# An encoder step on eight cores: order of weight splits, bank additions and gating on VectorE and ScalarE

## The edit

In both down projections only units up to `last_part(d) + 4` are split ahead of the addition of d, the rest behind it. In the attention output projection the pace is one unit for every two d in place of two for each d, and three more units (up to `U_WO + 8`) are split during the last pair of heads. In the first steps of the up projections a new `Ffn.ahead` caps how far ahead splits run. In the gMLP the splits of the output weights begin ahead of the v norm and go on beside the u part, gating is done in thirds, and each addition of the output projection stands ahead of one split. Two blocks of small matmuls on TensorE come one k later. No arithmetic on the data is altered.

```diff
--- before.py
+++ after.py
@@ -65,6 +65,7 @@
 DOWN_PARTS = [(0, 8), (8, 16), (16, FT)]
 
 DOWN_FIRST = 3
+DOWN_LEAD = 4
 DOWN_ORDER = [(d, part) for d in range(DOWN_FIRST) for part in range(2)] + [(d, 2) for d in range(DOWN_FIRST)] + [
     (d, part) for d in range(DOWN_FIRST, KT) for part in range(3)]
 RING_A, RING_B = 3, 9
@@ -752,6 +753,8 @@
             exponentials(act, 4 * p + 1)
             if more:
                 proj_high(act, p + 1, 0)
+            else:
+                splits.up_to(U_WO + 3)
             copy_turned(act, 4 * p)
             if more:
                 splits.up_to(U_KQ + 2 * p + 4)
@@ -764,14 +767,14 @@
                 splits.up_to(U_KQ + 2 * p + 5)
                 exponentials(act, 4 * p + 2)
             else:
-                splits.up_to(U_WO + 3)
+                splits.up_to(U_WO + 4)
             exponentials(act, 4 * p + 3)
             if more:
                 proj_high(act, p + 1, 2)
             else:
-                splits.up_to(U_WO + 4)
+                splits.up_to(U_WO + 7)
             copy_turned(act, 4 * p + 2)
-        splits.up_to(U_WO + 6)
+        splits.up_to(U_WO + 8)
         attended_high(act, PAIRS - 1)
 
     def maxima(dve, m):
@@ -851,7 +856,7 @@
             if more:
                 proj_low(dve, p + 1, 2)
                 splits.up_to(U_KQ + 2 * p + 5)
-        splits.up_to(U_WO + 5)
+        splits.up_to(U_WO + 8)
         attended_low(dve, PAIRS - 1)
 
 
@@ -1133,6 +1138,10 @@
                     norm_out.sums_beside(pe, d)
             norm_out.last_sums(pe)
 
+        def ahead(self, j):
+
+            return min(ahead(self.up0 + 2 * j + 1), self.up0 + 6 + 3 * j)
+
         def parts(self, j):
 
             return 1 if whole(self.up0 + 2 * j + 1) else 2
@@ -1150,7 +1159,7 @@
                         act.wait_ge(up_sum, c - 1)
                     act.activation(a_low[:, c % 2, :k, :n], self.up_psum(j, n, 2 * n)[:, :k, :], ACT.Copy)\
                         .then_inc(up_low, 1)
-                    splits.up_to(ahead(self.up0 + 2 * j + 1))
+                    splits.up_to(self.ahead(j))
                 if 2 <= j <= FT + 1:
                     c2 = c - 2
                     act.wait_ge(conv0, 2 * c2 + 1)
@@ -1175,9 +1184,10 @@
                     act.activation(act_hl[:, j - 3, 0, :m], prod[:, c3 % 2, :m], ACT.Copy).then_inc(act_hi, 1)
                     act.activation(act_b[:, j - 3, :m], prod[:, c3 % 2, :m], ACT.Copy).then_inc(act_bf, 1)
             for d in range(KT):
-                splits.up_to(ahead(self.down0 + last_part(d)))
+                splits.up_to(self.down0 + last_part(d) + DOWN_LEAD)
                 if d:
                     norm_out.act_beside(act, d - 1)
+                splits.up_to(ahead(self.down0 + last_part(d)))
             norm_out.act_after(act)
 
         def dve(self, dve, splits, norm_out):
@@ -1258,7 +1269,8 @@
         pool.dma_start(v_gain[:, :], a["v_gain"]).then_inc(g_in, 16)
 
     TRIPLES = ((0, 3), (3, 6), (6, KT))
-    GO_EARLY = 2
+    GO_BESIDE = 3
+    GO_EARLY = 5
     U_BANKS = (4, 5, 6, 0, 1, 2, 3, 4)
 
     def gmlp_pe(pe, norm_v, norm_u, norm_out):
@@ -1277,8 +1289,8 @@
                     mm = pe.matmul(out, h_b[:, k, tok], w_lo[s][:, cols], start=False, stop=k == KT - 1)
                     if i == 1 and half == 1:
                         mm.then_inc(unit_used, 1)
-                    if k < 4:
-                        norm_v.one_sum(pe, 4 * k + 2 * i + half)
+                    if 1 <= k < 5:
+                        norm_v.one_sum(pe, 4 * (k - 1) + 2 * i + half)
             if k in (1, 2):
                 c0, rows = TOKENS[k - 1]
                 if k == 2:
@@ -1296,7 +1308,7 @@
                         pe.matmul(out, x_tok[:, 0, d * P:(d + 1) * P], pick[:, 0, :], start=True, stop=False)
                         mm = pe.matmul(out, x_tok[:CK, 1, d * P:(d + 1) * P], pick[:CK, 1, :], start=False, stop=True)
                     mm.then_inc(xt_turned, 1)
-            if k == 5:
+            if k == 6:
                 pe.wait_ge(n_root, norm_v.nth + 1)
                 norm_u.sums(pe)
         for d in range(KT):
@@ -1364,6 +1376,7 @@
             for half in range(2):
                 act.activation(v[:rows, i, half * BANK:(half + 1) * BANK], psum[:rows, 2 * i + half, :], ACT.Gelu,
                                scale=tok_rs[:rows, i:i + 1]).then_inc(gv_gelu, 1)
+        splits.up_to(U_GO + 1)
         act.wait_ge(gv_sq, 2)
         for i, (c0, rows) in enumerate(TOKENS):
             act.activation(v_rs[:rows, i:i + 1], v_rs[:rows, i:i + 1], ACT.Sqrt, scale=1.0 / D, bias=eps_col[:rows, :])\
@@ -1373,9 +1386,10 @@
         for d in range(KT):
             act.wait_ge(unit_used, U_GU + d + 1)
             act.activation(u[:, d, :], psum[:, U_BANKS[d], :N1], ACT.Copy).then_inc(gu_a, 1)
-        splits.up_to(U_GO + GO_EARLY)
+            splits.up_to(U_GO + 1 + min(d + 1, GO_BESIDE))
         act.wait_ge(gu_scaled, KT)
         act.activation(u[:, :, :], u[:, :, :], ACT.Gelu).then_inc(gu_gelu, 1)
+        splits.up_to(U_GO + GO_EARLY)
         act.wait_ge(gv_done, 2)
         act.dma_start(a["gv_out"], v[:DEC, 1, :]).then_inc(gv_stored, 16)
         for d in range(KT):
@@ -1383,10 +1397,14 @@
             act.activation(h1_hl[:, d, 0, :], u[:, d, :], ACT.Copy).then_inc(gs_hi, 1)
             act.activation(h1_b[:, d, :], u[:, d, :], ACT.Copy).then_inc(gs_b, 1)
         for d in range(KT):
-            splits.up_to(ahead(U_GO + d))
             if d:
                 norm_out.act_beside(act, d - 1)
+            splits.up_to(U_GO + GO_EARLY + 1 + d)
         norm_out.act_after(act)
+
+    def gated_low(dve, d):
+        dve.wait_ge(gs_hi, d + 1)
+        dve.tensor_tensor(h1_hl[:, d, 1, :], u[:, d, :], h1_hl[:, d, 0, :], ALU.subtract).then_inc(gs_lo, 1)
 
     def gmlp_dve(dve, splits, norm_v, norm_u, norm_out):
         splits.up_to(ahead(U_GV + 4))
@@ -1420,23 +1439,24 @@
             dve.tensor_tensor(u[:, d, :], u[:, d, :], psum[:, U_BANKS[d], N1:2 * N1], ALU.add).then_inc(gu_sum, 1)
             dve.wait_ge(gu_sum, d + 1)
             dve.tensor_tensor(u[:, d, :], u[:, d, :], rs[:, :N1], ALU.mult).then_inc(gu_scaled, 1)
+            splits.up_to(U_GO + 1 + min(d + 1, GO_BESIDE))
         for i, (lo, hi) in enumerate(TRIPLES):
-            splits.up_to(U_GO + min(2 * i + 1, GO_EARLY))
             dve.wait_ge(mix_mm, 2 * (i + 1))
             dve.tensor_tensor(mix_bias[:, lo:hi, :], psum[:, 5 + i, :N1 * (hi - lo)].rearrange("p (d n) -> p d n", n=N1),
                               mix_bias[:, lo:hi, :], ALU.add).then_inc(mixed, 1)
-        for d in range(KT + 1):
-            if d < KT:
-                dve.wait_ge(mixed, d // 3 + 1)
+            if i == 0:
                 dve.wait_ge(gu_gelu, 1)
+            dve.wait_ge(mixed, i + 1)
+            for d in range(lo, hi):
                 dve.tensor_tensor(u[:, d, :], u[:, d, :], mix_bias[:, d, :], ALU.mult).then_inc(gated, 1)
-            if d:
-                dve.wait_ge(gs_hi, d)
-                dve.tensor_tensor(h1_hl[:, d - 1, 1, :], u[:, d - 1, :], h1_hl[:, d - 1, 0, :], ALU.subtract)\
-                    .then_inc(gs_lo, 1)
+                if d > lo:
+                    gated_low(dve, d - 1)
+            if i == 0:
+                splits.up_to(U_GO + GO_EARLY)
+            gated_low(dve, hi - 1)
         for d in range(KT):
-            splits.up_to(ahead(U_GO + d))
             add_out(dve, x1[:, d, :], slice(0, N1), d % 4, N1, U_GO + d, go_part, go_out, d + 1)
+            splits.up_to(U_GO + GO_EARLY + 1 + d)
             norm_out.dve_beside(dve, d)
         norm_out.dve_after(dve)
 
@@ -1493,9 +1513,9 @@
         act.wait_ge(k_stored, 16 * PAIRS)
         act.wait_ge(v_stored, 16)
         for d in range(KT):
-            splits.up_to(min(ahead(U_WO + d), U_WO + 6 + WO_PACE * d))
             if d:
                 norm0.act_beside(act, d - 1)
+            splits.up_to(U_WO + 9 + d // WO_PACE)
         norm0.act_after(act)
         ffn0.act(act, splits, norm_v)
         gmlp_act(act, splits, norm_v, norm_u, norm1)
@@ -1520,7 +1540,8 @@
         dve.wait_ge(k_stored, 16 * PAIRS)
         dve.wait_ge(v_stored, 16)
         for d in range(KT):
-            splits.up_to(min(ahead(U_WO + d), U_WO + 6 + WO_PACE * d))
+            if d:
+                splits.up_to(U_WO + 9 + (d - 1) // WO_PACE)
             add_out(dve, x0[:, d, :], slice(0, N0), WO_BANKS[d], N0, U_WO + d, wo_part, wo_out, d + 1)
             norm0.dve_beside(dve, d)
         norm0.dve_after(dve)
```

## The computation

```python
D_MODEL, SEQ, DEC_SEQ, PAST_LEN, CHUNK = 1024, 1024, 32, 256, 64
N_HEADS, HEAD_DIM, D_FF, MLP_BLOCK, N_GROUPS = 16, 64, 2816, 128, 16

def rms_norm(x, g):
    return x * lax.rsqrt(jnp.mean(x * x, axis=-1, keepdims=True) + EPS) * g

def band_attn_prompt(h, w_qkv, table, w_o):      # each 64-chunk sees 9 chunks of keys
    ...
    s = jnp.einsum('bqhd,bkhd->bhqk', q_c, k_c) * scale + bias
    p = jax.nn.softmax(jnp.where(valid, s, NEG), axis=-1)
    ...
    return o @ w_o, k[:, S - keep:], v[:, S - keep:]

def gmlp_proj(h, w_in, v_gain):
    z = jax.nn.gelu(h @ w_in, approximate=False)
    u, v = jnp.split(z, 2, axis=-1)
    return u, rms_norm(v, v_gain)

def gmlp_prompt(h, w_in, v_gain, w_s, b_s, w_out):
    ...
    mixed = jnp.einsum('gpq,bnqgd->bnpgd', ws, vb) + b_s.T[None, None, :, :, None]
    return (u * mixed.reshape(B, S, GMLP_WIDTH)) @ w_out

def conv_ffn(h, hist, w_up, conv_w, conv_b, w_down):
    a = h @ w_up
    full = jnp.concatenate([hist, a], axis=1)
    c = conv_b
    for j in range(CONV_W):                       # CONV_W = 3
        c = c + full[:, j:j + T] * conv_w[j]
    gate, val = jnp.split(c, 2, axis=-1)
    return (jax.nn.silu(gate) * val) @ w_down, full[:, -(CONV_W - 1):]

# x += mixer(rms_norm(x)); x += conv_ffn(rms_norm(x)), twice; y = rms_norm(x)
```

## The kernel as it stood

| | before |
|---|---|
| median of 3 runs | 636.58 us (636.06 to 663.28) |
| profiled execution, its own time | 633.9 us |
| its span (slowest core) | 632.0 us (cores 627.6 to 632.0) |
| TensorE matmul busy | 588.5 us, 93% |
| VectorE busy | 473.4 us, 75% |
| ScalarE busy | 400.0 us, 63% |
| granted clock, mean by core | 0.967 to 0.975 |
| chain that ended last | TensorE 67%, VectorE 17%, ScalarE 9%, issue 5% |

### One profiled run, no edit

How to read it: one execution, slowest core, us unless ns; L and a number is a source line. 1 busy time by engine, 2 the same in 40 slices (tenths; PEclk the granted TensorE clock), 3 DMA queues, 4 the chain that set the end, 5 groups by cost and what they waited for, 6 DMA issues and landing times.

```text
span 632.0 us, 11994 instructions; the slowest of 8 cores (627.6 to 632.0 us)
## 1 busy us (share of the span) xinstructions
PE 588.5 (93%) x4439; PEld 490.9 (78%) x4448; DVE 473.4 (75%) x1004; ACT 400.0 (63%) x839; POOL 40.1 (6%) x85
## 2 busy tenths in 40 slices
PE   5999999999999978799999997999998899999795
PEld 3565587878888866699999986966586799999695
DVE  5751247778877877799999998761668879998972
ACT  5541336655555666798787878653567878878651
POOL 0320011211221200000000000000000000000000
PEclk9999999999999989999999997999997799999888
DMA  8563322333433296517786788994078929998901
GB/s 253 151 198 85 106 99 80 105 102 87 122 114 91 70 299 200 178 62 233 241 265 201 224 268 262 315 293 181 0 214 312 316 73 305 311 309 275 310 2 36
DMA packets 35130, 116.04 MB, mean 184 GB/s; under 512 B 4672, under 2 KB 5856, under 8 KB 34944
## 3 DMA queue, kind: packets, MB, share of 16 engines
q1 hardware_dynamic: 31168, 102.46, 51.3%
q0 software_dynamic: 3712, 12.66, 6.8%
q10 hardware_dynamic: 192, 0.15, 0.1%
HBM read 113.34 MB, written 1.92 MB: 182 GB/s over the span
## 4 chain that ended last, share of the span: by engine, by line
PE 67%; DVE 17%; ACT 9%; issue 5%; DMA 1%; DVEq 0%; ACTq 0%
PE psum L863 8%; PE psum L1103 7%; PE psum L1092 7%; PE psum L437 6%; DVE b_lo L283 5%; PE psum L1106 4%; PE psum L867 4%; PE psum L485 3%; PE psum L629 3%; PE psum L486 3%; PE psum L487 3%; DVE a_lo L283 3%; PE psum L608 3%; PE psum L439 3%; ACT b_hi L278 2%
## 5 line engine op out<-in xcount | busy, mean ns | idle before, releaser
L283 DVE TENSOR_TENSOR a_lo<-a_raw,a_hi 128x1024 bf16<-128x1024 f32 (+2 forms) x66 | 70.3, 1082 | 45.1 <-ACT a_hi L278 45.1
L283 DVE TENSOR_TENSOR b_lo<-b_raw,b_hi 128x1024 bf16<-128x1024 f32 (+1 forms) x70 | 81.9, 1192 | 20.7 <-ACT b_hi L278 20.6
L278 ACT ACTIVATE a_hi<-a_raw 128x1024 fp32r<-128x1024 f32 (+2 forms) x66 | 61.4, 947 | 43.5 <-PE psum L487 33.0
L278 ACT ACTIVATE b_hi<-b_raw 128x1024 fp32r<-128x1024 f32 (+1 forms) x70 | 70.3, 1036 | 5.2 <-PE psum L867 3.7
L437 PE MATMUL psum<-gx,a_hi 128*128 128x384 f32 (+1 forms) x384 | 65.2, 321 | 0.0
L437 PEld LDWEIGHTS psum<-gx,a_hi 128*128 128x128 f32 x384 | 58.9, 189 | 3.8 <-issue 3.3
L1166 ACT ACTIVATE conv_t<-psum,taps 128x194 f32<-128x194 f32 (+1 forms) x88 | 38.2, 484 | 31.2 <-DVE psum L1214 31.2
L1103 PE MATMUL psum<-h_hl,b_hi 128*128 128x392 f32 (+1 forms) x296 | 56.2, 332 | 0.0
L1224 DVE SCALAR_TENSOR_TENSOR conv_t<-psum,taps,conv_t 128x194 f32<-128x194 f32 (+1 forms) x176 | 55.7, 379 | 0.0
L485 PE MATMUL psum<-a_hi,gx 128*128 128x512 f32 x90 | 52.1, 579 | 0.0
L863 PE MATMUL psum<-act_hl,b_hi 128*128 128x388 f32 (+1 forms) x216 | 44.1, 345 | 5.4 <-DVE x L876 3.5
(11 more groups left out here) (206 smaller groups left out, 1257.1 us busy)
## 6 DMA issues: line engine op xcount, KB each, us to landing
b_raw<-in_w_up SPq DMA_DIRECT2D x49, 512.0 KB, 6.7
a_raw<-in_w_up SPq DMA_DIRECT2D x24, 512.0 KB, 8.0
a_raw<-in_w_kq SPq DMA_DIRECT2D x16, 512.0 KB, 3.6
b_raw<-in_w_down SPq DMA_DIRECT2D x16, 512.0 KB, 6.5
extra_raw<-in_w_up SPq DMA_DIRECT2D x15, 512.0 KB, 6.1
b_raw<-in_w_g SPq DMA_DIRECT2D x13, 512.0 KB, 7.0
a_raw<-in_w_down SPq DMA_DIRECT2D x12, 512.0 KB, 7.2
a_raw<-in_w_v SPq DMA_DIRECT2D x16, 256.0 KB, 5.5
```

Of the source, the lines that this page charges most:

```text
L278: act.activation(w_hi[s][:, :width], w_raw[r][:, :width], ACT.Copy).then_inc(hi_made, 1)
L283: engine.tensor_tensor(w_lo[s][:, :width], w_raw[r][:, :width], w_hi[s][:, :width], ALU.subtract)\
```

## Expected

TensorE, busy 93% of the span, was taken to set the end, so only idle time and slow clock could be gained: 5.5 + 4.5 + 3 + 1 = 14 us, 636.6 to 622.6, likeliest 623.5 us, range 617 to 631.

## On the chip

Run time went down by 1.0%.

| | before | after |
|---|---|---|
| median time | 636.51 us (4 runs) | 630.06 us (4 runs) |
| ratio | 1 | 0.9898, 95% interval 0.9876 to 0.9921 |
| profiled execution, its own time | 633.9 us | 629.5 us |
| span of its slowest core | 632.0 us | 627.5 us |
| mean granted clock by core | 0.967 to 0.975 | 0.972 to 0.983 |

The change makes the kernel 1.0% faster. The time is inside the predicted range of 617 to 631 us, but the gain is 6.5 us, a little under half of the 13 us that were forecast.

The account below looks back on a forecast made before the run.

Parts of the forecast that it names:

- First down projection: First ConvFFN's down projection: TensorE's 3.47 us wait behind six splits goes, plus about 2 us of clock; 5.5 us gain.
- Second down projection: Second ConvFFN's down projection, same pattern: 3.19 us wait, then a block of 2.01 us in place of 1.25; 4.5 us gain.
- Attention output projection and first ConvFFN: Waits of some 6 us in the output projection, but four splits move into the first ConvFFN's start; 1 us gain counted.
- some waits will reappear elsewhere: Allowance on the whole sum: likeliest time taken as 623.5 us in place of 622.6.
- gMLP, forecast 3 us: gMLP output: TensorE waits 2.88 us behind six splits, and the clock is low from 474 to 505 us; 3 us gain.
- strong counter-argument of the forecast: VectorE limits first ConvFFN; moved splits (4 x 1.16 us) return as waits, gMLP's u part held up; 639 us. Over 2% slower: 0.02.

## Looking back

### Why the prediction was half right

The forecast was 623.5 us, a gain of 13 us; the gain was 6.5 us. The main cause of the measured gain is the order in the two down projections: with that alone the kernel takes 626.2 us, 1.46% less than before. The main cause of the missing half is the cap on how far splits may run ahead in the first steps of each ConvFFN, and next to it the slower pace of splits in the attention output projection. With both taken out and all else of the change kept, the kernel takes 622.9 us, 1.92% less than before.

- **First down projection, forecast 5.5 us (3.47 us of wait and 2 us of low clock): right.** The stage fell from 54.40 to 49.27 us, by 5.1 us. The addition of the first tile now has three splits ahead of it in place of seven (the forecast counted two and six), VectorE makes the others while TensorE works on the next tile, and TensorE's block of eight matmuls behind the old wait takes 1.66 us in place of 2.96. The addition stood behind the splits in VectorE's program, and in the timeline too it came only after them, although TensorE had finished the bank almost 7 us earlier (core 6, 378.8 and 385.5 us): work that is not needed yet delays work that is. The Trainium skill says the same of the queues of ScalarE and VectorE ("strict FIFO", PSUM — Partial Sum Buffer, section "Engine vs sequencer instructions"), and by that rule the trace agrees.
- **Second down projection, forecast 4.5 us from the same cause: right**, 4.2 us (45.03 to 40.81).
- **Attention output projection and first ConvFFN, forecast 1 us of gain: wrong in sign.** This term cost 2.75 us (the first down projection began at 364.39 us in place of 361.64). The forecast saw that splits move into a stage in which VectorE is busy, and that the low part of the ConvFFN's fifth weight unit comes late (TensorE waits 1.5 to 2.4 us for it now); it took these for smaller than the 6 us of waits ahead of them. On VectorE two splits moved, not the four that it counted (on core 5 it had made 44 when the scaling began, in place of 46). In the ConvFFN's first half, the up projections, VectorE needs 13.9 us for three steps (of two units each) and TensorE 13.4 us, so TensorE soon stands at VectorE's limit: after the change the down projection begins 1.84 us after VectorE begins the product of the 18th step on all cores, before it did so on three. There the useful measure is how much of VectorE's work is done by a given time, not how soon TensorE starts. Between 245 and 290 us on core 5, VectorE's busy time fell from 40.0 us (14.04 + 11.91 + 14.06) to 35.65 us (11.70 + 11.87 + 12.08), by 4.4 us. It had done 1.6 us more between 225 and 245 us (15.96 in place of 14.33), which leaves 2.7 us, and the down projection began 3.1 us later there (363.79 for 360.71). On core 3, where VectorE had not been at the limit before, it began only 0.1 us later.
- **The cap in the same term: not costed at all.** The forecast did not work out which units the first steps may split under it. In the first ConvFFN it leaves one in the first step, where without it there are four. With it taken out the down projection began at 362.01 us in place of 364.39 (363.82 us with the cap taken out of the second ConvFFN alone), so it costs some 2 us there. The slower pace of splits makes up another 1.5 us (362.01 to 360.47 us with the old pace).
- **Start of the second ConvFFN: no term in the sum, and 1.9 us lost** (68.01 to 69.90 us from its fifth unit to its down projection, on one core 6 us). The cap counts units, and one of those that it allows is used whole and needs no split, so the first step makes none, and TensorE waits 1.4 to 3.4 us for the seventh unit. Without the cap the stage is back at 67.94 us. The sentence that "some waits will reappear elsewhere" set aside 1 us for all of this.
- **gMLP, forecast 3 us: right in direction, over-sized.** It gave 0.8 us, 93.81 to 92.99, and 93.81 to 93.05 with this part alone. The wait of 2.88 us did go, and the second ConvFFN's first tile began 80.7 us after the gMLP in place of 84.9. But its first four units then took 12.4 us in place of 9.2. Each tile's round on VectorE in the gMLP's output projection, 0.29 + 0.29 + 1.23 + 0.35 us, lasts 2.0 us from one addition to the next (485.20 to 487.22 us), while TensorE makes a tile and its sums in 1.8 us (484.78 to 486.55 us), so it ends ahead of VectorE and waits in the ConvFFN instead (0.8 and 1.6 us on core 5). Ahead of the projection, splits made beside the u part delayed the mixing matmuls by 0.7 us (12.51 to 13.20 us from the u part to them), and one wait of 1.55 us became four, of 3.4 us together. The parts of the gMLP change were not tried one by one.

The sum with the measured terms: 5.1 + 4.2 + 0.8 - 2.75 - 1.9 = 5.5 us (rounded), against 5.75 us by which the last sums came earlier at the median core and 6.5 us in the times. The strong counter-argument of the forecast, that VectorE limits the first ConvFFN and the moved splits return as waits, named a mechanism that acted, but priced the moved splits at 4.6 us; they cost some 1.5 us, and the cap, which neither the forecast nor this argument held, cost about 2 us in each ConvFFN. That the time fell inside the range owes something to the width of the range, as a term of the wrong sign and a missing one stood in the sum.

### What to carry to other kernels

In an engine that runs in program order, put what another engine waits for ahead of what is only prefetched; this is where the gain was, with a handful of moved lines. But first ask which engine paces the next stage: if it is the one whose work is being put off, count its idle time up to that stage, since what it doesn't do there comes back once the other engine's lead is used up. A limit on how far ahead to work has to be checked step by step for the units that it really lets through; one that counts units of which some need no work can let through none.

### What was not expected of the hardware

The same wait can cost itself alone or itself and a slow stretch behind it. At the seventh unit of the second ConvFFN after the change TensorE waited 1.91 us on core 3, and the block behind it took 1.27 us; on core 5 it waited 3.35 us, and the blocks behind it took 2.18 and 3.48 us, where the same blocks take 1.25 and 2.07 us on that core without the cap. These are the two levels of TensorE's clock, 2.4 and 1.2 GHz. It looks as if the length of the wait decided, but other rows show that it doesn't do so alone. In the second down projection on core 5 a wait of 1.91 us was followed by a slow block (2.15 us), and in the kernel without the cap the same wait at the fifth unit of the first ConvFFN was followed by a fast block on core 2 and a slow one on core 4:

```profile
271.30 1.69 PE L1108 MATMUL psum<-h_hl,b_hi 128*128 128x392 f32 x8 [3.02 <-DVE b_lo L284]
```

```profile
272.42 2.98 PE L1108 MATMUL psum<-h_hl,b_hi 128*128 128x392 f32 x8 [3.01 <-DVE b_lo L284]
```

What makes the difference is not shown here. Core 5 ended at 627.5 us where core 3, which had been slower before the change, ended at 622.8 us; its stage behind the fifth unit of the second ConvFFN took 74.35 us, on the others 69.5 to 70.1, and so the slowest core of the profiled execution was the one with the long wait. The Trainium skill (TensorE: Matmul & The Clock Gate, Part 1) describes the array as gated down to 1.2 GHz after idle time. These rows agree in that each slow block stands behind a wait, but not every wait has a slow block behind it.
